# Eight buffers for normalised rows, and 30 instead of 28 expert weight blocks converted ahead, three of them during the output projection

## The chip, the cores and the metric

One Trainium2 chip, all 8 of its cores. The batch has four sequences; cores 2b and 2b + 1 share sequence b, each owning one half of its 2048 latent tokens (1024 tokens). The cores run the same program and do not wait for each other. The metric is the device time of one execution in microseconds, that of the slowest core.

## What is computed

One layer of a diffusion backbone. The parts that matter here, from the reference:

```python
mix = jnp.concatenate([ret, from_heads(att)], -1) @ w_o
h = layer_norm(DEEPNORM_ALPHA * x + mod_x[2][:, None] * mix, ln1_w, ln1_b)
y = moe(modulate(h, mod_x[3], mod_x[4]))
x_out = layer_norm(DEEPNORM_ALPHA * h + mod_x[5][:, None] * y, ln2_w, ln2_b)

def modulate(x, shift, scale):
    y = plain_norm(x) * (1.0 + scale[:, None].astype(F32)) + shift[:, None].astype(F32)
    return y.astype(x.dtype)
```

`ret` is a bidirectional retention over the own half, with states carried in from the other half and the context; `att` is multi-head latent attention over 2304 keys. `moe` picks for every token one of 4 groups and in it 2 of 8 gated experts (`silu(t @ w_gate) * (t @ w_up)`, weighted, `@ w_down`), each expert of 2048 x 512, 2048 x 512 and 512 x 2048 float32 weights. All weights come in as float32; the kernel multiplies in bfloat16.

## The kernel before, in words

Five programs run side by side, one for each engine, written out by hand in order, with semaphores between them: `pool_program`, `sync_program`, `tensor_program`, `scalar_program`, `vector_program`. A wait `e.wait_ge(...)` holds only the engine that it stands on, and everything behind it on that engine.

**Stages.** (1) Modulation, and normalising the other half. (2) The states stage: keys and values of the other half and the context in two groups of heads (`b_tile`), the sums over them (`b_states`), and meanwhile the own rows (`xno`, `own_transposes`). (3) Compressed keys and values (weights `wc`, waited for at L731). (4) Own projections for four pairs of heads, from `wkvD` and `wqg`, each loaded again when its last use is over. (5) Attention, 16 units, with the late modulation weights (`wlate`) beside it. (6) Output projection: 32 tiles n = 8 cb + t, for each column block cb of 512 columns the 8 row blocks t; tile n sums 16 products in PSUM bank n % 8 and needs `F1` of tile n - 8 from DVE. The weights `wo[cb % 2]` are loaded by POOL. Ahead of tile 16 stands the router's bias product in bank 5, which waits for `F1` of tile 13, and tile 21 waits until DVE has read it, after its tile 15. (7) First normalisation and the normalised rows. (8) Routing, on DVE with a few TensorE products. (9) The expert stage, 47 tiles: 32 experts, and after every second one an overflow tile that takes tokens beyond 128 for an expert. An overflow tile without tokens loads nothing. (10) Second normalisation and output.

**Output projection on DVE.** `projected(n)` is three instructions: `F1` (L1883, PSUM times the gate into `tmpo[n % 2]`), `F2` (L1887, adds `xr[n % 2]`, the 256 KB block of x, into `acc[t]`), and statistics (L1889). `xr` is loaded by SP (L597) in two buffers; load n waits for `F2` of tile n - 2. Just behind the first `xr` SP loads the two broadcast vectors `L1W` and `L1B` (1 MB each).

**The queues.** Every transfer that changes the number format is issued by POOL, so all weight loads go through POOL's queue (q0 in the profile), one behind the other. SP's queue (q1) carries plain loads: x, tables, `xr`, and the stores of the normalised rows to `h2d`. Both queues are served by the same 16 DMA engines.

**Conversions.** `cast(c)` (L406) copies one expert weight block, DRAM to DRAM, from float32 (4 MB) to a bfloat16 copy in `ewc` (2 MB); the list `CAST` says which. In the expert stage `load_static` takes a converted block from `ewc` (L483), else the float32 original (L485). Before the change 28 of 96 blocks are converted: all three of experts 3, 7, 11, 15, 19, 23, 27, 31 and 13, and the gate of expert 21. They are issued at fixed places of POOL's program: 2 after the states weights; 3 in the states stage, each when a block of the own rows has landed; 17 around the own projections; 6 in the attention.

**Normalised rows.** For row block t, ACT writes `nb[t % 3]` (L1413, "h2n"), TensorE transposes it ("Ft"), SP stores it to `h2d` (L603), from where the tokens of each expert are gathered. With three buffers ACT waits, for t of 3 and more, until block t - 3 is transposed and stored. `nb` lies at 139 to 151 KB, over `wo[0]`.

**The ring.** Five slots of 16 KB hold expert weight blocks; unit u = 3 n + kind uses slot u % 5 and waits until unit u - 5 has been used. Units 0 to 2 are issued when the output projection is done, units 3 and 4 (whose slots lie over `nb`, `L1B` and `L1W`) after all rows are transposed and stores 5, 6 and 7 have landed.

Of the kernel before, what the change touches and what calls it, by code (L numbers as in the profile page):

```python
# [11 lines left out]
AF = mybir.ActivationFunctionType  # L12
# [33 lines left out]
CAST = [(x, kind) for x in (3, 7, 11, 15, 19, 23, 27, 31, 13) for kind in range(3)] + [(21, 0)]  # L46
# [91 lines left out]
def program(known):  # L138
# [180 lines left out]
    nb = [tile("nb%d" % i, 139 + 4 * i, [2048]) for i in range(3)]  # L319
# [35 lines left out]
    with st:  # L355
# [3 lines left out]
        def pview(b, off, dims, parts=128):  # L359
# [6 lines left out]
                  "d_out", "d_h2_0", "d_h2_1", "d_h2_2", "d_y0", "d_y1", "d_xg0", "d_xg1", "d_cast"]  # L366
# [19 lines left out]
        def pool_program(e):  # L386
# [23 lines left out]
            for c in range(3):  # L410
                e.wait_ge(S["d_xo1"], at("d_xo1", "xo", 3 + 2 * c))
                cast(c)
# [54 lines left out]
            for cb in range(4):  # L467
                e.wait_ge(S["pe"], at("pe", "late", 14 + cb) if cb < 2 else at("pe", "F", cb - 2, 7))
                s = "d_wo%d" % (cb % 2)
                e.dma_start(out=row(wo[cb % 2], 8192), in_=laid_out(w_o, cb, 8192)).then_inc(S[s], up(s, "wo", cb, by=16))  # L470

# [56 lines left out]
            for t in (5, 6, 7):  # L528
                e.wait_ge(S["d_h2_%d" % (t % 3)], at("d_h2_%d" % (t % 3), "h2", t))
            load(1, 0)  # L530
            load(1, 1)
            e.wait_ge(S["pool"], at("pool", "xg0", 1))
# [23 lines left out]
        def sync_program(e):  # L556
# [44 lines left out]
            for t in range(8):  # L601
                e.wait_ge(S["act"], at("act", "h2n", t))
                e.dma_start(out=h2d.ap()[t * 128:(t + 1) * 128, :], in_=nb[t % 3][:, :]).then_inc(S["d_h2_%d" % (t % 3)], up("d_h2_%d" % (t % 3), "h2", t, by=16))  # L603
# [14 lines left out]
        def tensor_program(e):  # L618
# [431 lines left out]
            for t in range(8):  # L1050
                e.wait_ge(S["act"], at("act", "h2n", t))
                for half in range(2):
# [4 lines left out]
                    for k in range(8):  # L1057
                        kc = half * 8 + k
                        m = e.transpose(psb[2 * (t % 2) + half][:, k * 128:(k + 1) * 128], nb[t % 3][:, kc * 128:(kc + 1) * 128], ident[:, :])
# [65 lines left out]
        def scalar_program(e):  # L1125
# [268 lines left out]
            for i in range(12):  # L1394
# [12 lines left out]
                if 3 <= i < 11:  # L1407
                    t = i - 3
                    e.wait_ge(S["dve"], at("dve", "h2nmr", t))
                    if t >= 3:  # L1410
                        e.wait_ge(S["pe"], at("pe", "Ft", t - 3, 1))
                        e.wait_ge(S["d_h2_%d" % (t % 3)], at("d_h2_%d" % (t % 3), "h2", t - 3))
                    a(e.activation(out=nb[t % 3][:, :], in_=acc[t][:, :], func=AF.Identity, scale=STT[:, 60 + t, 3:4], bias=STT[:, 60 + t, 4:5]), "h2n", t)  # L1413
# [35 lines left out]
        def vector_program(e):  # L1449
# [474 lines left out]
            e.wait_ge(S["pe"], at("pe", "G", 7))  # L1924
            settle()
# [35 lines left out]

            for k, oh in enumerate((o_oh1, o_oh2)):
# [32 lines left out]
            r(e.tensor_tensor(out=SEL[:, 5, :], in0=SEL[:, 1, :], in1=SEL[:, 2, :], op=ALU.add), "til")  # L1995
# [266 lines left out]
```

## Time and profile before

| | us |
|---|---|
| three runs: median (lowest to highest) | 2670.93 (2656.18 to 2703.33) |
| the profiled execution | 2669.39 |
| its span, slowest core (core 4) | 2667.8 |
| spans of the other cores | 2587.9 to 2664.4 |
| granted TensorE clock, mean of a core | 0.829 to 0.838 |
| busy, core 4: TensorE products | 1681.2 (63%) |
| busy, DVE | 1131.4 (42%) |
| busy, ACT | 758.4 (28%) |
| weight queue q0 | 396.20 MB, 83.8% of the engines' span |
| SP's queue q1 | 59.02 MB, 6.6% |

The span goes from the first to the last instruction of a core; the profiled execution's own time is 1.6 us longer. "Busy" counts an engine's instructions in flight, so a high share does not make it the bound: the chain that ended last and the waits tell that. The times of stages on core 4: states from about 131, compressed keys from 345, own projections from 412, attention from 830, output projection from 1185 to 1298, routing from 1371, experts from 1411 to 2558. POOL, SP, ACT, DVE and PE in the rows are the engines; PEld is TensorE's loading of weights.

### The profile page before, as it was taken

To read this page: it belongs to the slowest core of one execution; us is meant where nothing else is said; L and a number is where in the kernel's file an instruction comes from. 1 tells how busy PE (TensorE), PEld (TensorE's weight loads), DVE (VectorE), ACT (ScalarE), POOL (GpSimd) and SP (SyncE) were. 2 spreads that over 40 slices of the span, in tenths; PEclk is the share of its full clock that TensorE was granted. 3 is DMA by queue.
4 is the path that set the end of the run, shared out by engine and by line. 5 is a ranking of instruction groups with operands and counts; after the bars stand their busy time and mean duration, and the time that the engine had idled before them with its cause. 6 is when DMAs were issued, how large, how long until landed. Compare 5 with 4: busy or idle time off the path is not lost.

```text
span 2667.8 us, 30028 instructions; the slowest of 8 cores (2587.9 to 2667.8 us)
## 1 busy us (share of the span) xinstructions
PE 1681.2 (63%) x9424; PEld 819.2 (31%) x9564; DVE 1131.4 (42%) x2401; ACT 758.4 (28%) x1593; POOL 255.6 (10%) x332
## 2 busy tenths in 40 slices
PE   1259977787777888889526435646664746565620
PEld 1224453334433443334223212313331323222210
DVE  4343523455546777775853212312231323122248
ACT  3413524344444555530341101111111111111113
POOL 0000000000001000000002111212211212111100
PEclk9569988899999999999757777878887878788765
DMA  8999899998899999965657999999999999999974
GB/s 216 174 184 129 146 157 114 134 119 118 123 116 164 136 148 140 148 147 134 114 147 135 232 174 167 216 177 214 228 213 173 219 186 223 166 242 177 212 289 203
DMA packets 58552, 457.15 MB, mean 171 GB/s; under 512 B 20512, under 2 KB 20512, under 8 KB 28448
## 3 DMA queue, kind: packets, MB, share of 16 engines
q0 software_dynamic: 45008, 396.20, 83.8%
q1 hardware_dynamic: 13392, 59.02, 6.6%
q8 instruction: 83, 1.36, 0.2%
q14 instruction: 69, 0.57, 0.1%
HBM read 909.48 MB, written 120.59 MB: 386 GB/s over the span
## 4 chain that ended last, share of the span: by engine, by line
PE 35%; DMA 33%; DVE 14%; issue 7%; ACT 5%; another core or an unknown queue 4%; DVEq 1%; SPq 0%; POOL 0%; ACTq 0%; POOLq 0%
DMA ring<-ewc 11%; PE ps L652 8%; DMA ring<-ew_gate 7%; PE ps L1106 5%; PE ps L1121 4%; DMA ring<-ew_down,oix 4%; PE ps L1039 3%; PE ps L1100 3%; DMA wada<-w_ada 2%; DVE rec L1825 2%; PE ps L1003 2%; PE ps L987 2%; DMA ring<-ew_up 2%; DMA wkvD<-w_own 2%
## 5 line engine op out<-in xcount | busy, mean ns | idle before, releaser
L1106 PE MATMUL ps<-ring,xgT 128*128 128x512 bf16 x752 | 231.1, 476 | 178.6 <-DMA ring<-ew_up 140.6
L1121 PE MATMUL ps<-ring,hidT 128*128 128x512 bf16 x705 | 201.2, 449 | 214.2 <-DMA ring<-ew_down 168.8
L2052 DVE TENSOR_TENSOR hid<-ps,sgt 128x512 bf16<-128x512 f32 x47 | 32.5, 691 | 633.8 <-PE ps L1106 633.8
L1424 ACT ACTIVATE xgT<-ps,modsT 128x128 bf16<-128x128 bf16 x376 | 136.2, 467 | 418.6 <-PE ps L1091 418.6
L1100 PE MATMUL ps<-ring,xgT 128*128 128x512 bf16 x751 | 189.5, 411 | 74.2 <-DMA ring<-ew_gate 46.3
L2063 DVE SCALAR_TENSOR_TENSOR yt<-ps,gsl,G 128x512 f32<-128x512 f32 x188 | 136.5, 746 | 202.6 <-PE ps L1121 198.2
L1378 ACT ACTIVATE pt<-ps 128x512 bf16<-128x512 f32 x288 | 165.4, 599 | 147.6 <-PE ps L987 123.6
L1432 ACT ACTIVATE sgt<-ps 128x512 f32<-128x512 f32 x47 | 28.1, 597 | 575.8 <-PE ps L1100 575.7
L1106 PEld LDWEIGHTS ps<-ring,xgT 128*128 128x128 bf16 x752 | 85.9, 117 | 321.4 <-issue 275.3
L1121 PEld LDWEIGHTS ps<-ring,hidT 128*128 128x128 bf16 x752 | 79.9, 112 | 320.4 <-issue 273.3
L1100 PEld LDWEIGHTS ps<-ring,xgT 128*128 128x128 bf16 x752 | 77.0, 104 | 181.7 <-issue 108.8
L652 PE MATMUL ps<-wkvD,xm_own 128*128 128x512 bf16 x499 | 123.3, 405 | 11.7 <-DMA wkvD<-w_own 9.0
L1843 DVE TENSOR_TENSOR sumd<-sumd,pt 128x512 f32<-128x512 f32 x176 | 121.8, 692 | 19.6 <-DVE sumd L1843 0.9
L986 PE MATMUL ps<-qnh,knh 128*128 128x512 bf16 x266 | 103.3, 388 | 33.3 <-DVE qnh L1808 16.5
L652 PE MATMUL ps<-wqg,xm_own 128*128 128x512 bf16 x496 | 123.0, 400 | 1.0 <-issue 0.2
L1039 PE MATMUL ps<-wo,mixT 128*128 128x512 bf16 x502 | 112.1, 384 | 5.6 <-DVE mixT L1828 5.1
L987 PE MATMUL ps<-qrT,kpeT 128*128 128x512 bf16 x279 | 109.5, 393 | 6.1 <-ACT pt L1378 3.2
L1003 PE MATMUL ps<-pt,vh 128*128 128x512 bf16 x288 | 110.7, 393 | 1.1 <-ACT pt L1378 0.8
L2043 DVE TENSOR_SCALAR xgT<-ps,modsT 128x128 bf16<-128x128 bf16 x376 | 98.5, 333 | 0.2 <-DVE gsl L2037 0.2
L1488 DVE TENSOR_TENSOR t1D<-ps,rr 128x256 f32<-128x256 f32 x64 | 27.2, 424 | 158.0 <-ACT vt L1261 90.9
L626 PE MATMUL ps<-sTb,wada 128*128 128x2 bf16 x512 | 15.7, 165 | 105.7 <-DMA wada<-w_ada 105.7
L652 PEld LDWEIGHTS ps<-wkvD,xm_own 128*128 128x128 bf16 x512 | 51.7, 104 | 72.4 <-issue 25.7
(380 smaller groups left out, 2631.4 us busy)
## 6 DMA issues: line engine op xcount, KB each, us to landing
ring<-ewc POOLq DMA_DIRECT2D x28, 2048.0 KB, 37.1
ring<-ew_up POOLq DMA_DIRECT2D x23, 2048.0 KB, 23.8
ring<-ew_down POOLq DMA_DIRECT2D x23, 2048.0 KB, 36.3
ring<-ew_gate POOLq DMA_DIRECT2D x22, 2048.0 KB, 18.7
wlate<-w_late POOLq DMA_DIRECT2D x16, 2048.0 KB, 23.2
ewc<-ew_gate POOLq DMA_DIRECT2D x10, 2048.0 KB, 38.3
ewc<-ew_up POOLq DMA_DIRECT2D x9, 2048.0 KB, 53.7
ewc<-ew_down POOLq DMA_DIRECT2D x9, 2048.0 KB, 37.0
```

Of the source, the lines that this page charges most:

```text
L652: m = e.matmul(ps[b][:, 0:n], lhsT=xm[src][:, kc, t * 128:(t + 1) * 128], rhs=w[:, kc, c0:c0 + n], start=(kc == 0), stop=(kc == 15))
L986: e.matmul(ps[b][:, :], lhsT=knh[h % 2][:, kt * 128:(kt + 1) * 128], rhs=qnh[h % 2][:, qb * 512:(qb + 1) * 512], start=True, stop=False)
L987: m = e.matmul(ps[b][:, :], lhsT=kpeT[:, kt * 128:(kt + 1) * 128], rhs=qrT[:, h, qb * 512:(qb + 1) * 512], start=False, stop=True)
L1003: m = e.matmul(ps[bO][:, :], lhsT=vh[h % 2][:, kt, :], rhs=p[:, :], start=(kt == 0), stop=(kt == 17))
L1039: m = e.matmul(ps[n % 8][:, :], lhsT=mixT[:, kc, t * 128:(t + 1) * 128], rhs=wo[cb % 2][:, kc, :], start=(kc == 0), stop=(kc == 15))
L1100: m = e.matmul(ps[2][:, :], lhsT=xgT[n % 2][:, kc, :], rhs=ring[r][:, kc, :], start=(kc == 0), stop=(kc == 15))
L1106: m = e.matmul(ps[3][:, :], lhsT=xgT[n % 2][:, kc, :], rhs=ring[r][:, kc, :], start=(kc == 0), stop=(kc == 15))
L1121: m = e.matmul(ps[5 + q % 3][:, :], lhsT=hidT[n % 2][:, fc, :], rhs=view(ring[r], fc * 2048 + nb_ * 512, [[1, 512]]), start=(fc == 0), sto ...
L1378: a(e.activation(out=PE_P[n % 8][:, :], in_=ps[E_BANK[("qk", u, kt)]][:, :], func=AF.Exp, scale=ATT_SCALE), "exp", u, kt)
L1424: a(e.activation(out=xgT[n % 2][:, kc, :], in_=psb[0][:, kc * 128:(kc + 1) * 128], func=AF.Identity, scale=modsT[:, 3, kc:kc + 1], bias=mo ...
L1843: v(e.tensor_tensor(out=s[:, :], in0=s[:, :], in1=p[:, :], op=ALU.add), "sum", u, kt)
L2063: v(e.scalar_tensor_tensor(out=yt[n % 2][:, c * 512:(c + 1) * 512], in0=ps[5 + q % 3][:, :], scalar=GSL[:, SLOT[n]:SLOT[n] + 1], in1=G2[:, ...
```

## The change

Four edits. `nb` gets eight buffers, one for each row block, so ACT no longer waits for a buffer; the new places lie over other tiles that are done by then, each with a wait for that tile's last reader, and DVE waits for the stores of the rows ahead of its own first writes over them. The third conversion of the states stage (c = 2) leaves it. Three conversions (c = 2, and the new 28 and 29, `up` and `down` of expert 21) are issued by POOL behind the second, third and fourth load of `wo`. The two early ring loads wait for the stores of rows 0 to 2, and POOL waits for the other five behind them.

```diff
-CAST = [(x, kind) for x in (3, 7, 11, 15, 19, 23, 27, 31, 13) for kind in range(3)] + [(21, 0)]
+CAST = [(x, kind) for x in (3, 7, 11, 15, 19, 23, 27, 31, 13) for kind in range(3)] + [(21, 0), (21, 1), (21, 2)]
...
-    nb = [tile("nb%d" % i, 139 + 4 * i, [2048]) for i in range(3)]
+    nb = [tile("nb%d" % i, kb, [2048]) for i, kb in enumerate((139, 143, 147, 203, 57, 61, 105, 109))]
...
-            for c in range(3):
+            for c in range(2):
                 e.wait_ge(S["d_xo1"], at("d_xo1", "xo", 3 + 2 * c))
                 cast(c)
...
                 e.dma_start(out=row(wo[cb % 2], 8192), in_=laid_out(w_o, cb, 8192)).then_inc(S[s], up(s, "wo", cb, by=16))
+                if cb:
+                    cast((2, 28, 29)[cb - 1])
...
-            for t in (5, 6, 7):
-                e.wait_ge(S["d_h2_%d" % (t % 3)], at("d_h2_%d" % (t % 3), "h2", t))
+            for t in range(3):
+                e.wait_ge(S["d_h2_%d" % t], at("d_h2_%d" % t, "h2"))
             load(1, 0)
             load(1, 1)
+            for t in range(3, 8):
+                e.wait_ge(S["d_h2_%d" % t], at("d_h2_%d" % t, "h2"))
...
                     t = i - 3
                     e.wait_ge(S["dve"], at("dve", "h2nmr", t))
-                    if t >= 3:
-                        e.wait_ge(S["pe"], at("pe", "Ft", t - 3, 1))
-                        e.wait_ge(S["d_h2_%d" % (t % 3)], at("d_h2_%d" % (t % 3), "h2", t - 3))
-                    a(e.activation(out=nb[t % 3][:, :], in_=acc[t][:, :], func=AF.Identity, scale=STT[:, 60 + t, 3:4], bias=STT[:, 60 + t, 4:5]), "h2n", t)
+                    if t == 0:
+                        e.wait_ge(S["pe"], at("pe", "F", 2, 7))
+                    if t == 3:
+                        e.wait_ge(S["dve"], at("dve", "wrs"))
+                    if t in (4, 5):
+                        e.wait_ge(S["dve"], at("dve", "F1", 31))
+                    if t in (6, 7):
+                        e.wait_ge(S["dve"], at("dve", "F2", 31))
+                    a(e.activation(out=nb[t][:, :], in_=acc[t][:, :], func=AF.Identity, scale=STT[:, 60 + t, 3:4], bias=STT[:, 60 + t, 4:5]), "h2n", t)
...
             e.wait_ge(S["pe"], at("pe", "G", 7))
+            e.wait_ge(S["d_h2_3"], at("d_h2_3", "h2"))
...
+            for t in (6, 7):
+                e.wait_ge(S["d_h2_%d" % t], at("d_h2_%d" % t, "h2"))
             for k, oh in enumerate((o_oh1, o_oh2)):
...
+            for t in (4, 5):
+                e.wait_ge(S["d_h2_%d" % t], at("d_h2_%d" % t, "h2"))
             v(e.tensor_tensor(out=ROW[:, :, :], in0=view(TB, T_CP1, [[0, 16], [1, 128]]), in1=view(SEL, 0, [[1, 16], [0, 128]]), op=ALU.is_equal), "ROW")
```

The rest follows from the names: eight semaphores `d_h2_0` to `d_h2_7` instead of three, and `nb[t]` for `nb[t % 3]` in the store and the transposes.

## Rows read from the trace of the kernel before

**Rows 1.** The page of the slowest core: its span.

```profile
span 2667.8 us, 30028 instructions; the slowest of 8 cores (2587.9 to 2667.8 us)
```

**Rows 2.** The chain that ended last, expert stage: start us, length us, what.

```profile
2084.59 35.81 DMA ring<-ewc
...
2143.48 46.70 DMA ring<-ew_up
...
2220.80 33.77 DMA ring<-ewc
...
2272.07 44.88 DMA ring<-ew_gate
...
2363.39 37.06 DMA ring<-ewc
```

**Rows 3.** Timeline of POOL, states stage: start us, us, line, transfer, idle before.

```profile
312.77 0.50 POOL L406 DMA_DIRECT2D ewc<-ew_down  x1 [26.51 <-PE ps L652]
...
337.62 0.53 POOL L419 DMA_DIRECT2D wkvD<-w_own  x1 [23.81 <-PE ps L687]
...
444.92 0.54 POOL L419 DMA_DIRECT2D wkvD<-w_own  x1 [103.50 <-PE ps L767]
```

**Rows 4.** DMA issues of 280 to 320 us: KB each, us to landing.

```profile
ewc<-ew_down POOLq DMA_DIRECT2D x1, 2048.0 KB, 22.5
wc<-w_ckp POOLq DMA_DIRECT2D x1, 1280.0 KB, 31.9
```

**Rows 5.** DMA issues of 440 to 480 us.

```profile
wkvD<-w_own POOLq DMA_DIRECT2D x1, 2048.0 KB, 44.5
ewc<-ew_down POOLq DMA_DIRECT2D x1, 2048.0 KB, 61.0
```

**Rows 6.** Timeline of PE: start us, us, line, operation, count, idle before.

```profile
345.41 10.55 PE L652 MATMUL ps<-wc,xm_oth 128*128 128x320 bf16 x64 [8.41 <-DMA wc<-w_ckp]
...
489.81 6.50 PE L652 MATMUL ps<-wkvD,xm_own 128*128 128x512 bf16 x16 [9.02 <-DMA wkvD<-w_own]
```

**Rows 7.** DMA of 399 to 441 us: queues (packets, MB, share).

```profile
q0 software_dynamic: 170, 4.52, 97.2%
q1 hardware_dynamic: 144, 0.52, 4.9%
...
GW<-ret_gn_w SPq DMA_DIRECT2D x1, 512.0 KB, 41.9
```

**Rows 8.** DMA issues of 1260 to 1280 us.

```profile
xr<-x_own SPq DMA_DIRECT2D x9, 256.0 KB, 2.6
```

**Rows 9.** Timeline of POOL around the output projection.

```profile
1173.20 0.53 POOL L470 DMA_DIRECT2D wo<-w_o  x1 [16.45 <-PE ps L987]
1215.06 0.53 POOL L470 DMA_DIRECT2D wo<-w_o  x1 [41.34 <-PE ps L1039]
```

**Rows 10.** DMA issues of 1160 to 1180 us.

```profile
wo<-w_o POOLq DMA_DIRECT2D x1, 2048.0 KB, 18.3
```

**Rows 11.** DMA issues of 1200 to 1220 us.

```profile
wo<-w_o POOLq DMA_DIRECT2D x1, 2048.0 KB, 14.5
```

**Rows 12.** Timeline of DVE, output projection and routing.

```profile
1197.41 0.69 DVE L1887 SCALAR_TENSOR_TENSOR acc<-xr,tmpo 128x512 f32<-128x512 f32 x1 [2.81 <-DMA xr<-x_own]
...
1229.94 0.69 DVE L1887 SCALAR_TENSOR_TENSOR acc<-xr,tmpo 128x512 f32<-128x512 f32 x1 [7.65 <-DMA xr<-x_own]
...
1238.65 0.67 DVE L1883 TENSOR_TENSOR tmpo<-ps,G 128x512 f32<-128x512 f32 x1
...
1371.53 0.46 DVE L1926 TENSOR_TENSOR LGT<-ps,brt 128x288 f32<-128x288 f32 x1 [9.86 <-PE ps L1047]
```

**Rows 13.** Timeline of PE from 1190 us.

```profile
1241.98 0.56 PE L1032 MATMUL ps<-wr,shh 128*128 128x36 bf16 x16
...
1242.79 55.41 PE L1039 MATMUL ps<-wo,mixT 128*128 128x512 bf16 x251
```

**Rows 14.** Timeline of ACT: the one wait for a stored row buffer.

```profile
1344.70 2.09 ACT L1413 ACTIVATE nb<-acc,stats 128x2048 bf16<-128x2048 f32 x1 [9.71 <-DMA h2d<-nb]
```

More of the change, by code:

```diff
@@ L365, in program @@
         names += ["d_wada%d" % i for i in range(4)] + ["d_xt%d" % i for i in range(8)] + ["d_xo0", "d_xo1", "d_late0", "d_late1", "d_wo0", "d_wo1", "d_xr0", "d_xr1",
-                  "d_out", "d_h2_0", "d_h2_1", "d_h2_2", "d_y0", "d_y1", "d_xg0", "d_xg1", "d_cast"]
+                  "d_out", "d_y0", "d_y1", "d_xg0", "d_xg1", "d_cast"]
+        names += ["d_h2_%d" % i for i in range(8)]
         names += ["d_ring%d" % i for i in range(5)] + ["d_yy%d" % i for i in range(8)]
@@ L602, in sync_program @@
                 e.wait_ge(S["act"], at("act", "h2n", t))
-                e.dma_start(out=h2d.ap()[t * 128:(t + 1) * 128, :], in_=nb[t % 3][:, :]).then_inc(S["d_h2_%d" % (t % 3)], up("d_h2_%d" % (t % 3), "h2", t, by=16))
+                e.dma_start(out=h2d.ap()[t * 128:(t + 1) * 128, :], in_=nb[t][:, :]).then_inc(S["d_h2_%d" % t], up("d_h2_%d" % t, "h2", by=16))
             e.wait_ge(S["pe"], at("pe", "up", NTILE - 1))
@@ L1058, in tensor_program @@
                         kc = half * 8 + k
-                        m = e.transpose(psb[2 * (t % 2) + half][:, k * 128:(k + 1) * 128], nb[t % 3][:, kc * 128:(kc + 1) * 128], ident[:, :])
+                        m = e.transpose(psb[2 * (t % 2) + half][:, k * 128:(k + 1) * 128], nb[t][:, kc * 128:(kc + 1) * 128], ident[:, :])
                     m.then_inc(S["pe"], up("pe", "Ft", t, half))
```

## The prediction, made before the change was run

> **What bounds the kernel now.** Read the page first: the profiled execution has a span of 2667.8 us on its slowest core [rows 1], 1.6 us under its own time of 2669.4; the median of the runs is 2670.9. The sum below is made against 2669.4 and moved by 1.5 us at the end.
>
> Then the chain that ended last, in order of time. In the expert stage almost every long piece is a load into the ring: TensorE has its tokens and waits for weights. The pieces shown each stand at the start of a pair of experts (two experts and their empty overflow tile, nine ring units of which three move nothing), so their distances are the price of a pair: 2143.48 - 2084.59 = 58.9 us for experts 18 and 19, 77.3 for 20 and 21, 51.3 for 22 and 23, 91.3 for 24 and 25 [rows 2]. Pairs 18/19 and 22/23 have three units converted beforehand, 20/21 has one, 24/25 none. The stage is paid per byte that the weight queue reads.
>
> Third, POOL's timeline of the states stage with its issues. The third conversion is issued at 312.77 and takes 22.5 us; the compressed-projection weights `wc` stand behind it and land after 31.9 us, at 345.2 [rows 3, 4]. TensorE has waited for them 8.4 us [rows 6]. The queue then stays full: the next key/value weights, issued at 444.92, land after 44.5 us, and TensorE waits 9.0 us for them [rows 3, 5, 6].
>
> Fourth, the output projection. TensorE runs a tile (16 products) in 55.41 / 16 = 3.46 us almost without a hole [rows 13]. DVE needs about 2.2 us a tile when its `xr` is there: four tiles from 1229.94 to 1238.65 [rows 12]. It is ahead on average, but `xr` comes through SP's queue in two buffers, and DVE stops wherever a weight load is in flight.
>
> **The change, part by part.** (a) Expert stage, two units more converted (21 up and down). A pair with three units converted costs (58.9 + 51.3) / 2 = 55.1 us [rows 2], pair 20/21 with one costs 77.3. The two others turn it into a pair like its neighbours, 22 us less. The bounds: 77.3 less the dearer neighbour, 58.9, is 18; two units at the price of the first one, 91.3 - 77.3 = 14 us each, are 28. I take **-21**, near the neighbours' mean. The loads follow one another on one queue and nothing hides them, so this reaches the end.
>
> (b) States stage, one conversion fewer. Its time leaves the queue ahead of `wc`, 22.5 us [rows 4]. Not all of it is gained: `wc` then lands near 320, while TensorE cannot take it before the states' sums at about 337 (345.41 - 8.41 [rows 6]), and the queue is empty until POOL issues the key/value weights at 337.62 [rows 3]. Those start at once and no longer behind `wc`, whose tail ran to 345.2. From there to 489.4 the queue is full without a break, so the landing at 489.4 moves by 345.2 - 337.6 = 7.6 us. TensorE's own two waits are 8.4 and 9.0 us, which caps the gain at 17. I take **-9**, just above what the queue gives, as SP's loads there lose a rival too; bounds 0 and -17. From 489.8 on weights and engines shift together.
>
> (c) Output projection, three conversions. POOL spends 0.5 us on each issue, which is nothing. What counts is the queue they fill and SP's loads beside it. Beside conversions alone SP's queue crawls [rows 7]: a load of 128 rows is 144 packets, 9 on each of 16 engines, and it took 41.9 us, while the weight queue moved 170, so one for one. A conversion then is 4 to 5 packets an engine in its 17 to 22 us (the one behind a key/value load landed 17.0 us after it: 445.5 + 61.0 - 444.9 - 44.5 = 17.1 [rows 3, 5]). `xr` has 128 rows too, 2.6 us in a quiet queue [rows 8]. Beside a conversion it needs more turns than the conversion has: it lands when the conversion is over. Beside a weight load it gets about one: the load issued at 1215.06 landed after 14.5 us, at 1229.6, and DVE, waiting 7.65 us for `xr`, went on at 1229.94 [rows 9, 11, 12].
>
> Lay this along the old clock. The second `wo` load lands at 1173.2 + 18.3 = 1191.5 [rows 9, 10]; DVE's second tile goes at 1197.41 [rows 12], after a burst of 6 us in which the two broadcast vectors and `xr` come through. Now a conversion follows at 1191.5, to about 1210, and the burst comes after it: second tile at 1215, 17 late. At 1215 the third `wo` is issued, as TensorE still has free banks; the next `xr` but one lands with it at 1230. The second conversion runs from 1230 to 1248 and holds the one after; TensorE, which needs bank n - 8, stands from about tile 13. DVE goes on at 1249, TensorE ends the second column block near 1261 instead of 1242, and only then is the last `wo` issued. At tile 16 the router's bias product uses bank 5 and waits for DVE's tile 13; before, that tile was read at 1238.65 and the product ran at 1241.98 [rows 12, 13], 3.3 us of slack. Now DVE has tiles 9 to 12 left at 1262, its `xr` for tile 12 lands with the last `wo` at 1276, so tile 16 starts near 1279: **37 us** late. The third conversion (1276 to 1294) stops DVE at tile 13; TensorE reaches tile 21, which waits for the bias read after DVE's tile 15, at 1296 and gets it at 1300: **+5**. Each restart runs one slow tile (6.50 us for 16 products after the wait at 489.81 against 3.46 [rows 6, 13]): **+3**. Sum **+45**. With conversions of 12 us the same walk gives +30, with 22 us +60. If SP's loads slipped through freely it would be 0.
>
> A page of the Trainium skill prices a transfer lower: "DMA: Bandwidth & Descriptors", section "Anatomy of one DMA", fits about 2 us plus bytes over 436 GB/s. For the 4.2 MB that a conversion reads that would be an estimate of 11.6 us. The trace disagrees (17.1 to 22.5 us [rows 4, 5]); by the page the whole sum would be 15 us lower. I keep the trace.
>
> (d) Eight row buffers. ACT's only wait for a stored buffer is 9.71 us, at row block 3 of 8 [rows 14]. The wait falls, but ACT's next work, the square of row 6, needs DVE's pass over that row, which is not sooner; ACT only comes in time for it, without the backlog of the skipped steps. What is left for the router sums at 1371.53 [rows 12] I put at a third of the wait: **-3**, bounds 0 and -9.7. The new waits of ACT (routing weights, last tile read) are for work that DVE, in order, has done before it gives the row's statistics. The new waits of DVE for stores (row block 3 ahead of `LGT`, blocks 6 and 7, then 4 and 5 further on) are hidden by the transposes and router products of the last rows; behind them stands the whole routing, then gather and first expert, so a late store would cost its lateness, for a store of twice an `xr`'s bytes in a quiet queue at most twice 2.6 us [rows 8]. POOL issues the two early loads after three stores instead of the last three; they fill a quiet queue: 0.
>
> Sum: -21 - 9 + 45 - 3 = **+12**, so 2669.4 + 12 = 2681, and 2683 beside the median.
>
> **The rivals.** *B, SP's loads slip through.* For it: average DMA use in this stage leaves room, and the stage was bound by TensorE. Against it: the queue beside conversions [rows 7] and the `xr` that landed with the weights [rows 11, 12]. Then (c) costs one conversion turn per `xr`, about 18 / 5 = 3.6 us against the tile's 3.46, perhaps +3 to +15; the total is -30 to -18, 2641 to 2653. It needs an `xr` to take one turn, not nine. The same page, section "Queues, rings and completion order", says that an engine changes rings only after a whole packet, typically 9 to 17 descriptors; by that rule the nine rows' worth of an `xr` would be a single packet and B would be the case.
>
> *C, slower by over 2%.* The turns are dear for SP in the whole block: each stop lasts two transfers, as the next `wo` is issued before DVE has emptied its `xr` backlog, and TensorE is bound by DVE until tile 31. It decides from +86 us in (c), about five conversions of 17.1 us where my walk counts two and a half. For it: the 41.9 us of the load beside conversions [rows 7] is more than two conversions. Against it: only two `xr` can queue, and the last `wo` is not issued until TensorE is through the block before it, which leaves a gap. Time 2725 to 2745.
>
> *D, the conversions save little.* The last units come no faster because scatters and gathers fill the queue: (a) -5, total +28, 2699. Against it: four pairs in line [rows 2].
>
> *E, faster by over 2%.* B with both waits of (b) gone, 28 us of (a) and all of (d): -28 - 17 - 10 = -55, 2616, just past the bound.
>
> **How the numbers follow.** My case (+30 to +60 in (c)) has 0.55, B 0.2, D 0.1, C 0.1, E 0.05. About 2%, 53 us, is what a measurement of this kernel can tell from no change. Mine, B and D lie inside: same 0.85; faster 0.05, slower 0.10. My case alone spans 2666 to 2700. The range takes in B from below and the upper end of mine with D, leaving out C and E: 2640 to 2710.
>
> **What would show it.** In the profile after: `wc` waited for less than 1 us and the second key/value weights landing near 480; the first tile of the output projection 9 us earlier; DVE waits of 15 us and more for `xr`, each ending as a conversion lands; the bias product over 30 us later from the first tile; TensorE's clock below full after the stops; no ACT wait for stores; pair 20/21 at 55 us. Wrong if `xr` lands in under 6 us beside a conversion, or if TensorE's 16 remaining tiles start within 10 us of their old distance from the first.

## The result, and the profile after

The changed kernel takes 2703.5 us in the median of five runs (2695.2 to 2741.1), the kernel before 2670.9 in five runs beside it (2655.5 to 2732.7). The ratio is 1.013, 95% interval [1.0101, 1.016]: slower by some 35 us, clear of no change, and inside the 2% that the prediction called the same. 2683 was forecast, 2640 to 2710 as its range; 2703.5 lies in it, 20 us above the forecast and 6.5 under its upper end. So the balance has to be taken apart.

In some executions the cores of one die are granted a lower clock and take longer (in the profiled one of the changed kernel cores 0 to 3, 0.770 to 0.790), so ratios and means leave such executions and cores out, medians do not, and all rows are of core 4, which has 0.829 on both sides. It was the slowest core before; its span went from 2667.8 us [rows 1] to 2691.9, +24.1. Where the rest up to the ratio's 35 us lies is taken up in the balance. From the cores view and, below, the page of core 4 of the changed kernel:

```profile
core 4: 2691.9 us, clock 0.829
```

```profile
q0 software_dynamic: 45168, 400.40, 83.3%
q1 hardware_dynamic: 13392, 59.02, 6.6%
```

Both queues are as busy as before, on average: where the time is cannot be read there. By stages of core 4 it can:

| us on core 4 | before | after | moved | predicted |
|---|---|---|---|---|
| first `wo` load issued | 1156.22 | 1155.73 | -0.5 | -9 (b) |
| from there to `LGT` | 215.3 | 259.7 | +44.4 | +45 - 3 (c, d) |
| from `LGT` to the last expert product | 1183.2 | 1165.5 | -17.7 | -21 (a) |
| the rest | 113.1 | 111.0 | -2.1 | 0 |
| span | 2667.8 | 2691.9 | +24.1 | +12 |

**States stage.** POOL's timeline of the changed kernel; the columns are start us, us, line, transfer, idle time before and what ended it. These rows answer to [rows 3]; the third of them there was at 444.92.

```profile
284.52 0.50 POOL L407 DMA_DIRECT2D ewc<-ew_up  x1 [28.83 <-DMA xt<-x_own]
286.61 0.54 POOL L415 DMA_DIRECT2D wc<-w_ckp  x1 [1.58 <-PE ps L657]
...
344.23 0.53 POOL L420 DMA_DIRECT2D wkvD<-w_own  x1 [57.08 <-PE ps L692]
...
438.21 0.54 POOL L420 DMA_DIRECT2D wkvD<-w_own  x1 [90.37 <-PE ps L772]
```

The DMA issues of 280 to 300 us, with KB each and us to landing, and the piece of the chain of waits that covers them (start, length, what):

```profile
ewc<-ew_up POOLq DMA_DIRECT2D x1, 2048.0 KB, 23.0
xt<-x_own SPq DMA_DIRECT2D x2, 1024.0 KB, 27.9
wc<-w_ckp POOLq DMA_DIRECT2D x1, 1280.0 KB, 32.9
```

```profile
292.33 28.68 DMA xt<-x_own
```

The removed conversion had held `wc` back as well: its wait for own-row block 7 stood ahead of `wc`'s issue. Without it `wc` is issued at 286.61 instead of 313.27, beside the loads of the own rows 6 and 7, which run through SP's queue. The last of them lands at 292.33 + 28.68 = 321.0 (309.8 before), just behind `wc` (286.61 + 32.9 = 319.5), TensorE has its states 6.6 us later, and `wkvD` goes out at 344.23 instead of 337.62 [rows 3].

PE's timeline (start, length, line, operation, idle before), which answers to the second row of [rows 6]:

```profile
489.00 4.98 PE L657 MATMUL ps<-wkvD,xm_own 128*128 128x512 bf16 x16 [15.01 <-DMA wkvD<-w_own]
```

TensorE came earlier to the second `wkvD` and waits 15.0 us for it instead of 9.0; it goes on at 489.0 against 489.8. The queue starts its full stretch at 344.23, with the first `wkvD`, where before it was `wc`'s tail to 345.2: 1 us earlier, and the landing moves by 0.8. Nothing was gained.

**Output projection.** POOL's timeline, answering to [rows 9], where the loads were issued at 1173.20 and 1215.06; the fourth was issued at 1242.69 there.

```profile
1172.70 0.53 POOL L471 DMA_DIRECT2D wo<-w_o  x1 [16.44 <-PE ps L992]
1173.22 0.51 POOL L407 DMA_DIRECT2D ewc<-ew_down  x1
1214.58 0.53 POOL L471 DMA_DIRECT2D wo<-w_o  x1 [40.86 <-PE ps L1044]
1215.11 0.51 POOL L407 DMA_DIRECT2D ewc<-ew_up  x1
1262.37 0.53 POOL L471 DMA_DIRECT2D wo<-w_o  x1 [46.75 <-PE ps L1044]
```

DVE's waits for `xr`, answering to [rows 12]:

```profile
1209.39 0.69 DVE L1897 SCALAR_TENSOR_TENSOR acc<-xr,tmpo 128x512 f32<-128x512 f32 x1 [18.73 <-DMA xr<-x_own]
1217.46 0.69 DVE L1897 SCALAR_TENSOR_TENSOR acc<-xr,tmpo 128x512 f32<-128x512 f32 x1 [5.99 <-DMA xr<-x_own]
1243.99 0.69 DVE L1897 SCALAR_TENSOR_TENSOR acc<-xr,tmpo 128x512 f32<-128x512 f32 x1 [22.28 <-DMA xr<-x_own]
...
1287.39 0.69 DVE L1897 SCALAR_TENSOR_TENSOR acc<-xr,tmpo 128x512 f32<-128x512 f32 x1 [20.97 <-DMA xr<-x_own]
...
1297.12 0.69 DVE L1897 SCALAR_TENSOR_TENSOR acc<-xr,tmpo 128x512 f32<-128x512 f32 x1 [7.65 <-DMA xr<-x_own]
```

The second of these rows is tile 1, the third tile 3, the fourth tile 12, the last tile 13.

And TensorE, answering to [rows 13]:

```profile
1246.22 15.60 PE L1044 MATMUL ps<-wo,mixT 128*128 128x512 bf16 x64 [18.37 <-DVE tmpo L1893]
1289.72 0.64 PE L1037 MATMUL ps<-wr,shh 128*128 128x36 bf16 x16 [27.90 <-DVE tmpo L1893]
1290.20 0.65 PE L1037 MATMUL ps<-wr,shl 128*128 128x36 bf16 x16
1290.68 54.63 PE L1044 MATMUL ps<-wo,mixT 128*128 128x512 bf16 x245
```

The chain of the profile reads in one sentence: a conversion follows a weight load, `xr` stands in SP's queue beside both (22.28 us), DVE has no x, TensorE has no free bank (18.37 us, then 27.90 at the router's bias product). That product runs at 1289.72, before it ran at 1241.98 [rows 13]: +47.7, and 18.4 + 27.9 = 46.3 us of it are the two waits. How slowly `xr` comes is seen in the DMA view of 1219 to 1243 us (queue, packets, MB, share), the stretch of the 22.28 us:

```profile
q0 software_dynamic: 173, 3.49, 95.3%
q1 hardware_dynamic: 140, 0.26, 5.0%
```

One `xr`, 0.26 MB in 140 packets, took these 24 us; the weight queue moved 173 packets and thirteen times the bytes. Cut into stretches of 3 us, the same view has 20 packets of `xr` beside 21 of the weight queue (1222 to 1225), then 26 beside 26, 24 beside 24 and 24 beside 25: nearly equal counts, as turns of one packet each give; and in 1243 to 1246, when the conversion runs out, SP's queue moves 105 beside 20. The windows view (PE busy, PEld, DVE, ACT, POOL, granted clock, DMA share, GB/s) shows what the stops do to the clock; the whole projection had 0.98 before.

```profile
1232.00:1290.00 58.00, 15.88 (x74) 6.89 (x75) 19.77 (x30) 0.00 (x0) 1.03 (x2) 0.65 0.78 138
1290.00:1350.00 60.00, 57.68 (x285) 26.02 (x281) 44.52 (x62) 6.65 (x10) 5.13 (x5) 0.97 0.31 84
```

The mean granted clock falls from 0.98 to 0.65 over the stretch of the stops and is back after it. In a finer cut it is 0.50, the lower of its two levels (1.2 GHz), from 1275 to 1289.7 us, where TensorE has been without a product since 1262; it is 0.80 over the first 10 us after the restart and 1.00 from then on.

**Routing and experts.** ACT's row at block 3 has no wait any more [rows 14], and `LGT` comes at 1415.42 instead of 1371.53 [rows 12], +43.9: 3.8 of the 47.7 us were given back behind the bias product.

```profile
1383.27 2.08 ACT L1423 ACTIVATE nb<-acc,stats 128x2048 bf16<-128x2048 f32 x1
```

```profile
1415.42 0.46 DVE L1937 TENSOR_TENSOR LGT<-ps,brt 128x288 f32<-128x288 f32 x1 [9.93 <-PE ps L1052]
```

The chain of waits in the expert stage, answering to [rows 2], with the start of one more pair ahead:

```profile
2125.07 37.46 DMA ring<-ewc
2185.57 37.58 DMA ring<-ewc
2246.21 38.09 DMA ring<-ewc
2301.52 45.62 DMA ring<-ew_gate
2390.67 38.12 DMA ring<-ewc
```

Pair 20/21 costs 2246.21 - 2185.57 = 60.6 us, against 77.3 before. Its neighbours cost 60.5 and 55.3, against 58.9 and 51.3: a part of what the pair gives goes back in them.

### The profile page after: what moved, and what is told of

It is laid out like the page before. It is cut to its first block, busy times and chain, and to the rows that moved or that the text cites. A ratio compares the mean times of both kernels' runs of the same rounds, so it can differ in the third digit from the quotient of the medians.

```text
span 2739.6 us, 30040 instructions; the slowest of 8 cores (2619.3 to 2739.6 us)
## 1 busy us (share of the span) xinstructions
PE 1829.6 (67%) x9424; PEld 864.3 (32%) x9564; DVE 1131.4 (41%) x2401; ACT 765.0 (28%) x1593; POOL 256.6 (9%) x334
## 4 chain that ended last, share of the span: by engine, by line
PE 41%; DMA 33%; DVE 9%; issue 6%; ACT 4%; another core or an unknown queue 4%; DVEq 0%; POOL 0%; SPq 0%; ACTq 0%; POOLq 0%
PE ps L657 14%; DMA ring<-ewc 12%; DMA ring<-ew_gate 9%; DMA xr<-x_own 5%; PE ps L1111 5%; PE ps L1126 4%; PE ps L1105 3%; PE ps L1008 2%; PE ps L992 2%; PE ps L991 2%; DMA wada<-w_ada 2%; DMA ring<-ew_down,oix 2%; DMA wkB<-w_states 1%; DMA yy<-y2d 1%
## 5 line engine op out<-in xcount | busy, mean ns | idle before, releaser
L1044 PE MATMUL ps<-wo,mixT 128*128 128x512 bf16 x502 | 141.3, 453 | 20.5 <-DVE tmpo L1893 13.3
L657 PE MATMUL ps<-wkvD,xm_own 128*128 128x512 bf16 x499 | 138.9, 442 | 2.6 <-ACT kpeT L1235 1.3
L657 PE MATMUL ps<-wqg,xm_own 128*128 128x512 bf16 x496 | 137.8, 436 | 1.4
L992 PE MATMUL ps<-qrT,kpeT 128*128 128x512 bf16 x279 | 122.0, 437 | 4.6 <-issue 2.9
L991 PE MATMUL ps<-qnh,knh 128*128 128x512 bf16 x266 | 115.8, 435 | 12.4 <-DVE qnh L1818 9.2
L1008 PE MATMUL ps<-pt,vh 128*128 128x512 bf16 x288 | 122.8, 437 | 1.0 <-ACT pt L1383 0.5
L1044 PEld LDWEIGHTS ps<-wo,mixT 128*128 128x128 bf16 x512 | 56.9, 112 | 104.0 <-issue 104.0
```

The lines of the kernel that those rows point to most:

```text
L657: m = e.matmul(ps[b][:, 0:n], lhsT=xm[src][:, kc, t * 128:(t + 1) * 128], rhs=w[:, kc, c0:c0 + n], start=(kc == 0), stop=(kc == 15))
L991: e.matmul(ps[b][:, :], lhsT=knh[h % 2][:, kt * 128:(kt + 1) * 128], rhs=qnh[h % 2][:, qb * 512:(qb + 1) * 512], start=True, stop=False)
L992: m = e.matmul(ps[b][:, :], lhsT=kpeT[:, kt * 128:(kt + 1) * 128], rhs=qrT[:, h, qb * 512:(qb + 1) * 512], start=False, stop=True)
L1008: m = e.matmul(ps[bO][:, :], lhsT=vh[h % 2][:, kt, :], rhs=p[:, :], start=(kt == 0), stop=(kt == 17))
L1044: m = e.matmul(ps[n % 8][:, :], lhsT=mixT[:, kc, t * 128:(t + 1) * 128], rhs=wo[cb % 2][:, kc, :], start=(kc == 0), stop=(kc == 15))
```

## The experiments

Three groups ran, each on one chip with the kernel before beside it: e1 to e4; e6 to e9; e10 to e13. Chips differ by some 15 to 17 us in total time (the kernel before has medians of 2669.2, 2654.0 and 2652.1 us there), so ratios are to the kernel before of the same group. The first two columns of the table are means over the eight cores of each profiled execution (six for e3, four for the changed kernel; the row of before has its same four, cores 4 to 7); the standard error of a mean is 1.3 to 3.4 us for the first column and 0.1 to 1.8 for the second, 4.2 for e9 and 2.9 for e8, in each of which the third `wo` was issued late on some cores. The second column hardly depends on the chip: 255.9 for e6 beside 256.1, 202.1 for e13 beside 202.1 on e8's cores 4 to 7.

| | first `wo` issued | to `LGT` | median us | ratio |
|---|---|---|---|---|
| before | 1153.2 | 214.4 | 2670.9 | |
| the change | 1151.9 | 256.1 | 2703.5 | 1.013 [1.0101, 1.016] |
| e1 buffers alone | 1153.9 | 209.7 | 2668.3 | 1.0007 [0.9988, 1.0026] |
| e2 none in output | 1152.0 | 210.4 | 2681.0 | |
| e3 `wc` gated | 1145.5 | 256.3 | 2691.5 | 1.0095 [1.0071, 1.012] |
| e4 x by SP, 8 loads | 1153.8 | 240.1 | 2683.9 | 1.0024 [0.9984, 1.0064] |
| e6 short rows | 1145.6 | 255.9 | 2675.8 | 1.0125 [1.0063, 1.0187] |
| e7 x ahead | 1145.3 | 215.2 | 2644.2 | 0.9997 [0.9958, 1.0035] |
| e8 two conversions | 1140.9 | 206.6 | 2646.1 | 0.9947 [0.9904, 0.999] |
| e9 third after ring | 1141.8 | 215.2 | 2646.6 | 1.0007 [0.9958, 1.0056] |
| e10 gate and x ahead | 1139.4 | 216.2 | 2637.7 | 0.9948 [0.9918, 0.9978] |
| e11 one in output | 1145.9 | 227.5 | 2651.4 | |
| e12 third in states | 1145.6 | 202.0 | 2623.7 | 0.9899 [0.9858, 0.9941] |
| e13 as e8 | 1140.1 | 202.1 | 2631.2 | 0.9913 [0.9883, 0.9943] |

**e1: the eight buffers alone**, conversions as before.

```diff
-CAST = ... + [(21, 0), (21, 1), (21, 2)]
+CAST = ... + [(21, 0)]
...
+            for c in range(3):
...
-                if cb:
-                    cast((2, 28, 29)[cb - 1])
```

> The eight row buffers alone, conversions placed and numbered as before the change (28, three of them in the states stage). Theory: ACT's wait of 9.7 us for a stored row is gone, but the router sums come only about 3 us sooner, so 3 us less than before: 2668. Rival: the whole wait reaches the end, 10 us less: 2661. Second rival: the new waits of DVE for stores bite, and it is no faster or slower than before.

From the first `wo` to `LGT` 209.7 us against 214.4 before (213.2 over all eight cores of before): 3.5 to 4.7 us are the buffers' share, which the total does not show, [0.9988, 1.0026].

**e2: the change without the three conversions of the output projection**; expert 21 keeps its gate alone, and block (3, down) stays float32.

```diff
-                if cb:
-                    cast((2, 28, 29)[cb - 1])
```

> The changed kernel without the three conversions of the output projection; down of expert 3 and up and down of expert 21 are read as float32, so 27 blocks are converted. Theory (the conversions in the output projection hold the loads of x): from the first to the last tile of the output projection 113 us again, router sums near 1369, the pair with expert 3 about 14 us dearer than before and the rest as before; the states stage as in the changed kernel. Total near 2671 + 14 - 3 = 2682. Rival (something else lengthens the projection, its clock or the shifted states stage): projection still over 140 us and the total near 2703 + 20 + 14.

The stretch is 210.4 us, as in e1. So the conversions there, and nothing else of the change, cost 256.1 - 210.4 = 46 us. The total is higher than e1's, though: the two executions that can be compared took 2674.3 and 2679.6 us, in the mean 8.6 over e1's 2668.3. The block left in float32 makes the expert stage longer, by 4.5 us in the mean of the cores and 11.8 on core 4 (1193.8 against 1182.0), and the states stage gives next to nothing (1152.0 against 1153.9).

**e3: the change with `wc` held until the last own rows have landed.**

```diff
+            e.wait_ge(S["d_xo1"], at("d_xo1", "xo", 7))
```

> The changed kernel, and POOL waits for the last own rows of x before it issues the compressed-projection weights. Theory (in the changed kernel these weights, issued 26 us sooner, take the place of the removed conversion beside the last two row loads, which land 11 us later and hold the states' sums): last rows land near 310, the first key/value weights are issued near 337 and the second land near 481, the output projection starts 8 us sooner, total 2695. Rival (the saved time is lost to other cores' traffic or was never on the path): output projection starts within 2 us of the changed kernel's, total 2703.

POOL's timeline of e3, core 4, and its DMA issues of 280 to 330 us:

```profile
312.53 0.54 POOL L416 DMA_DIRECT2D wc<-w_ckp  x1 [26.30 <-DMA xt<-x_own]
336.49 0.54 POOL L421 DMA_DIRECT2D wkvD<-w_own  x1 [23.42 <-PE ps L693]
...
432.35 0.54 POOL L421 DMA_DIRECT2D wkvD<-w_own  x1 [92.15 <-PE ps L773]
```

```profile
xt<-x_own SPq DMA_DIRECT2D x2, 1024.0 KB, 19.1
wc<-w_ckp POOLq DMA_DIRECT2D x1, 1280.0 KB, 11.6
```

The own rows land in 19.1 us instead of 27.9. `wc` takes 11.6 instead of 32.9, as in the change it stood in its queue behind the conversion issued at 284.52, which landed at 307.5. The first `wo` comes 8.4 us before e1's, 6.5 before e2's (errors near 2.6 us), and the ratio falls from 1.013 to 1.0095, some 9 us where 8 were expected; the two intervals overlap. The other two groups show the same with less: 1139.4 to 1141.8 with the gate, 1145.3 to 1145.9 without (e12 left aside, which has the third conversion there).

**e4: x not in 32 blocks through two buffers but in 8 loads of 1 MB, by SP, straight into the accumulators.**

```diff
+            for t in range(8):
+                e.dma_start(out=acc[t][:, :], in_=x_own.ap()[t * 128:(t + 1) * 128, :]).then_inc(S["d_ac%d" % t], 16)
...
-                s = "d_xr%d" % (n % 2)
-                e.wait_ge(S[s], at(s, "xr", n))
-                settle()
-                v(e.scalar_tensor_tensor(out=block, in0=xr[n % 2][:, :], scalar=ALPHA, in1=tmpo[n % 2][:, :], op0=ALU.mult, op1=ALU.add), "F2", n)
+                if cb == 0:
+                    e.wait_ge(S["d_ac%d" % t], 16)
+                settle()
+                v(e.scalar_tensor_tensor(out=block, in0=block, scalar=ALPHA, in1=tmpo[n % 2][:, :], op0=ALU.mult, op1=ALU.add), "F2", n)
```

> The changed kernel with all conversions where they are, but x is loaded by rows into the accumulators, eight loads of 1 MB ahead of the output projection, in place of the 32 blocks in two buffers. Theory (the loss is DVE waiting for blocks of x that need nine turns each beside the conversions): 72 turns in place of 288, all taken before the second conversion, so the projection takes 113 to 118 us, no DVE wait for x after the first block of tiles, and the rows of the normalisation lose their waits of 5 and 4 us too; total near 2703 - 48 - 8 = 2647, below the kernel before. Rival (the conversions slow the weight loads or the engines' access to memory themselves): projection still over 140 us.

A miss: DVE's timeline, core 4.

```profile
1212.93 0.69 DVE L1892 SCALAR_TENSOR_TENSOR acc<-acc,tmpo 128x512 f32<-128x512 f32 x1 [21.40 <-DMA acc<-x_own]
...
1231.37 0.69 DVE L1892 SCALAR_TENSOR_TENSOR acc<-acc,tmpo 128x512 f32<-128x512 f32 x1 [10.47 <-DMA acc<-x_own]
1257.89 0.69 DVE L1892 SCALAR_TENSOR_TENSOR acc<-acc,tmpo 128x512 f32<-128x512 f32 x1 [24.45 <-DMA acc<-x_own]
```

A quarter as many loads with four times the bytes starve as before, a load of 128 rows at a time: 24.45 us for the fifth, beside the third `wo` and the second conversion. After 1268 us DVE has no more waits for x, and that is all that was gained (240.1 against 256.1). So the two buffers were not the cause; whether SP's queue was is what e7 asks.

**e6: the change, the conversions written as 512 rows of 2048 elements.**

```diff
-                e.dma_start(out=laid_out(ewc, c, 8192), in_=laid_out(ew[KINDS[kind]], x, 8192)).then_inc(S["d_cast"], up("d_cast", "cast", c, by=16))
+                e.dma_start(out=bass.AP(ewc, c * 128 * 8192, [[2048, 512], [1, 2048]]), in_=bass.AP(ew[KINDS[kind]], x * 128 * 8192, [[2048, 512], [1, 2048]])).then_inc(S["d_cast"], up("d_cast", "cast", c, by=16))
```

> The changed kernel, every conversion written as 512 rows of 2048 elements in place of 128 rows of 8192; same bytes. Theory (both queues take turns packet for packet, and a conversion has only about 5 packets on an engine): if shorter rows give more and shorter packets, a block of x gets its nine turns inside a conversion, DVE waits under 10 us at a time, and the output projection takes about 125 us in place of 163: total near 2670. If the packet count of a conversion stays at about 80 in all, nothing changes: 2703. Rival (bytes decide, not turns): more packets but the same waits of about 20 us.

255.9 us, no change. In 42 us of the own projections, nearly all conversions (393 to 435), the weight queue moved 161 packets, against 170 in as long a stretch before [rows 7]: the shape in the program did not change the packets. So this run says nothing for or against the turns; what speaks for them are the equal packet counts above, and e4, where four times the bytes in as many packets took as long.

**e7: x loaded by POOL itself, in e4's eight loads, ahead of the first conversion, all three conversions kept.** SP keeps only `L1W` and `L1B`.

```diff
+                if cb == 1:
+                    e.wait_ge(S["pe"], at("pe", "pv", 15, 17))
+                    e.wait_ge(S["dve"], at("dve", "sumlo", 15))
+                    for t in range(8):
+                        e.dma_start(out=acc[t][:, :], in_=x_own.ap()[t * 128:(t + 1) * 128, :]).then_inc(S["d_ac%d" % t], 16)
...
+                if cb in ORD:
+                    cast(ORD[cb])
```

> The changed kernel, x loaded by rows into the accumulators as in the last experiment, but by POOL, in the weights' own queue ahead of the first of the three conversions. All three conversions stay behind the loads of the output projection's weights. Theory (the loads of x were held by the turns): x is there 20 us after the second weight load, at about 1212, no DVE wait for x after the first tiles; the conversions then delay only the next weight loads, by 2 us and 6 us; projection 113 + 8 = 121 us, total near 2703 - 42 - 9 = 2652. Rival (the conversions hold the projection through memory or the weight loads): projection over 140 us, total over 2680.

215.2 us against 255.9 for e6 on the same chip: 41 of the 46 us are gone though the same three conversions run. DVE's longest wait for x, core 4:

```profile
1173.55 0.69 DVE L1895 SCALAR_TENSOR_TENSOR acc<-acc,tmpo 128x512 f32<-128x512 f32 x1 [4.27 <-DMA acc<-x_own]
```

That shows the cause: x standing in SP's queue beside the conversions, not the conversions' bytes or their delay of TensorE's weights. Of the 41 us, 16 came with e4's loads alone, still in SP's queue; the other 25 came with the queue and the place ahead of the first conversion, which changed together and are not told apart. What is left over e1, 5.5 us, is of the size of TensorE's wait for the third `wo` at the bias product, 5.35 us on core 4.

**e8 and e13: as e7, with the gate of e3, and only two conversions (28 and 29, behind the third and fourth `wo`: `ORD = {2: 28, 3: 29}`); block (3, down) stays float32.**

```diff
-                if cb:
-                    cast((2, 28, 29)[cb - 1])
+                if cb in ORD:
+                    cast(ORD[cb])
```

> As the one before, and POOL waits for the last own rows before the compressed-projection weights; of the three conversions only those of expert 21 stay, behind the third and fourth weight load; down of expert 3 is read as float32. Theory: projection 113 us and no wait but for the first blocks, against the kernel before: states -9, waits for x in the normalisation -10, buffers -3, experts -21 + 14: total near 2642. Rival (gains overlap or are eaten by the ring loads): 2660.

> The version with two conversions in the output projection (28 and 29), the third (3, down) left out, wc gated, x ahead, beside the two others on one chip. My theory: 0.992 to 0.997, as measured before (0.9947). If the third conversion in the output projection costs its 8 us and gives them back in the expert stage, the version with all 30 and both repairs is equal to it within 0.3%.

0.9947 and 0.9913, both with intervals below 1, e13 a little under what was expected of it. 202.1 us in the stretch is 7.6 less than e1: with x ahead even the kernel before's own waits for `xr` [rows 12] are gone.

**e9: as e8, the third conversion issued behind the first three ring loads.**

```diff
             load(0, 2)
+            cast(2)
```

> As the one before, and the conversion of down of expert 3 is issued behind the first three ring loads, in the stretch in which the weight queue was idle before (1344 to 1371 us). Theory: it costs nothing in the queue, but the stores of the normalised rows stand beside it, and the routing waits for the fourth of them, up to 7 us; experts -14: total 2642 - 14 + 7 = 2635. Rival (the stores come through): 2628. Other rival (the stores and with them the gather lose the whole 18 us): 2646.

DVE's timeline, core 4:

```profile
1350.82 0.46 DVE L1937 TENSOR_TENSOR LGT<-ps,brt 128x288 f32<-128x288 f32 x1 [19.01 <-DMA h2d<-nb]
...
1372.96 0.76 DVE L1976 TENSOR_TENSOR OHk<-RT 128x256 f32<-128x256 f32 x2 [15.22 <-DMA h2d<-nb]
```

Here the conversion stands beside SP's stores of the normalised rows (30.9 us to landing), and DVE's new wait for the store of block 3 becomes the bound, 19.0 us. Its next one, for blocks 6 and 7, adds 15.2 us behind `LGT`, outside the second column; both waits stand on all eight cores, at 13.6 to 26.0 and 12.3 to 23.3 us. The expectation had only the first, at up to 7 us. It is the same starvation on another tensor; 1.0007.

**e10: all 30 conversions where the change has them, with both repairs** (the diffs of e3 and e7).

> All 30 blocks converted and eight row buffers, as in the change, with both repairs: the load of wc waits for the last own rows, and POOL loads the eight row blocks of x straight into the accumulators ahead of the first of the three conversions of the output projection. My theory (two separate causes: wc beside the own-row loads costs about 9 us at the first tile, SP's x loads starved beside conversions cost about 48 us): both gains add up, wo(0) to LGT about 210 us as with x ahead alone (210.4), first tile some 9 us earlier than there, ratio to the kernel before 0.992 to 0.996. Rival (the gate's 9 us are absorbed later, because the queue of the attention is full anyway): 1.000 as with x ahead alone.

The gains add up, 0.9948, but the stretch is 216.2 us, not 210. PE's timeline, core 4:

```profile
1239.40 0.64 PE L1036 MATMUL ps<-wr,shh 128*128 128x36 bf16 x16 [12.62 <-DMA wo<-w_o]
```

Now it is the weight queue itself that is full: x, conversion and `wo(2)` stand in line, that load lands after 39.3 us, and TensorE waits 12.6 us. The stretch is 14 us over e13's: that is the price of the conversion behind the second `wo` even when x does not starve.

**e11: the change with one conversion in the output projection**, c = 2 behind the second `wo`; expert 21 keeps its gate alone.

```diff
-                if cb:
-                    cast((2, 28, 29)[cb - 1])
+                if cb == 1:
+                    cast(2)
```

> The changed kernel with one conversion in the output projection instead of three (c = 2 behind the second wo load; expert 21 has its gate alone converted, 28 in all). My theory (TensorE has eight banks, so one stop of DVE by about 18 us is mostly hidden, and the cost comes from the second and third stops): wo(0) to LGT 218 to 226 us, where the kernel before has 215, and the changed one 260. Rival (each conversion costs the same, a third of the 48 us): 229 to 233 us. One look; the time itself near 2685.

227.5 us in the mean of the cores (221.6 to 235.1), one profiled execution: between my range and the rival's, with 229.0 on core 4 at the rival's edge. One conversion costs 227.5 - 209.7 = 18 us, about its own length, and three cost 46. So the eight banks of TensorE hid little or nothing of the first one. PE's timeline, core 4:

```profile
1212.44 10.52 PE L1044 MATMUL ps<-wo,mixT 128*128 128x512 bf16 x48 [2.24 <-DVE tmpo L1893]
1240.30 0.64 PE L1037 MATMUL ps<-wr,shh 128*128 128x36 bf16 x16 [17.34 <-DVE tmpo L1893]
```

The single conversion pushed DVE back, the third `wo` found the backlog, and the bias product waits 17.3 us for tile 13.

**e12: as e13, with the third conversion left in the states stage**, as before the change: all 30 converted, two of them in the output projection.

```diff
-            for c in range(2):
+            for c in range(3):
```

> All 30 converted, c = 2 left in the states stage as before the change, 28 and 29 behind the third and fourth wo load, x loaded ahead of them by POOL. My theory (removing the third conversion of the states stage gives 9 us if wc stays gated): the first tile comes some 9 us later than with both repairs, wo(0) to LGT about 203 us as with two conversions (202.2), so the two even out: ratio 0.995 to 0.999. Rival (the place in the states stage is free): wo(0) as early as with the gate, ratio 0.990 to 0.993.

The lowest ratio of all, 0.9899 [0.9858, 0.9941], some 27 us under the kernel before. The first `wo` does come 5.5 us later than e13's, as my theory had it, and the stretch is 202.0; its ratio was expected at 0.995 to 0.999 and came out lower, just below its rival's 0.990 to 0.993. The expert stage gives 3.6 us back (mean of the cores). e12 and e13 overlap in their intervals, so which of the two is better stays open. Both have lower ratios than e10, by intervals that overlap its own; both are faster than the kernel before by about 1%.

## Why the prediction was right, and where not

**(a) Expert stage, -21: mechanism right, somewhat too large.** Core 4 gained 17.7 us. The pair 20/21 lost 16.7, not 22, and its neighbours became 1.6 and 4.0 us dearer. The mis-sized term is the price of the pair as "a pair like its neighbours": the neighbours' price isn't fixed. Over cores 4 to 7 the gain is 12.7 us; the metric goes by the slowest.

**(b) States stage, -9: this step failed.** "Its time leaves the queue ahead of `wc`" was right, "SP's loads there lose a rival too" was not: the conversion also carried the wait that kept `wc` away from those loads. I had taken `wc` and, behind it, the first `wkvD` to be issued where they were. `wc` moved 26.7 us forward and took the conversion's place as the rival; the own rows landed 11 us later, and `wkvD` was issued 6.6 us later. What followed the queue from there on was right: it is full, and the landing moves with its start, by 0.8 us here. The sign "`wc` waited for less than 1 us" came true all the same, which shows how little it said. e3, with one wait more, brings the first `wo` forward by 8.4 us against e1 on its chip, the size that was predicted, and by 4 to 6 us in the other groups. By the change as it stands it was 0.5.

**(c) Output projection, +45: right in place, cause and sum, with errors that cancel, so the sum's closeness is in part luck.** 256.1 - 210.4 = 46 us. The walk put tile 16 37 us late and 8 more behind it; measured were 47.7 at tile 16 and nothing more behind it. Up to the last `wo` the walk holds: DVE went on at 1244 (1249 in the walk), and that load was issued at 1262.37 (1262). But the `xr` awaited there came at 1287.39 and not at 1276: the last `wo` landed after 20.5 us and not 14.5 [rows 11], and `xr` another 4.5 us later, beside the third conversion. So tile 16 lost the 11 us more. The third conversion did stop DVE at tile 13, as in the walk, until 1297.12. But TensorE, later by now, comes to tile 21 only near 1308 (1290.68 and five tiles of 3.4 us), when the bias has been read at 1302.89: the walk's +5 is 0. Of the +3 for slow restarts 1.8 us are seen, at the first (15.60 us for four tiles against 3.46 each), and none at the second, whose sixteen tiles take 54.63 us against 55.41. The first conversion costs 18 us (e11), the two others 46 - 18 = 28, 14 each, where one conversion is 17.1 us long in the prediction's terms. For that length the DMA issues of e10 give nearly the same: `ewc<-ew_up` landed at 1200.22 + 56.5 = 1256.7, `wo` just ahead of it at 1199.70 + 39.3 = 1239.0, 17.7 us for one conversion. By the Trainium skill, "DMA: Bandwidth & Descriptors", section "Anatomy of one DMA", the estimate was 11.6 us; the measured 17.7 decides.

**(d) Eight buffers, -3: right.** e1 shows 3.5 (eight cores against eight).

**The balance.** Predicted +12, measured +24.1 on core 4 of the traces, 33 us in the medians and 35 by the ratio: the direction was right, the size two to three times too small. The 12 us between +12 and +24 are 8.5 of (b), 3.3 of (a) and 2.4 of (c) and (d), less 2.1 behind the experts. For the other 9 us the core spans of all executions help. Over the four of the changed kernel that enter the ratio, core 4 has a mean of 2693.9 us and core 0 of 2698.8; over eleven of the kernel before, beside e1 to e4, 2663.5 and 2661.5. That is +30 and +37: the traced pair shows 6 us too little for core 4, and the metric goes by the slower of the two, now mostly core 0. In which stage core 0 loses more, no trace here shows. That 2703.5 lies in the range at all is partly luck: the upper end was made for dearer conversions in (c) and a smaller gain in (a), and the failed (b) used it up.

**The rivals.** B (SP's loads slip through, one turn each) is refuted by [rows 7]'s counterpart above, 140 packets of `xr` beside 173 of weights in 24 us and nearly equal counts in its stretches of 3 us, and by e4. By the Trainium skill, "DMA: Bandwidth & Descriptors", section "Queues, rings and completion order", a whole packet, typically of 9 to 17 descriptors, passes before an engine changes rings; by that rule the rows of an `xr` on one engine would have come at once. This trace disagrees for these loads: they come row by row, 10 to 26 packets in every 3 us from 1222 to 1243. C (+86) was not reached: two stops of TensorE, not one for each conversion. D is partly true, 3 us of it. The theories of my own that fell in the runs are that fewer, larger loads get through in time (e4), that TensorE's banks hide most of the first stop (e11), and that e12's later start shows in its total.

## What to carry to other kernels

A background transfer on one queue is not free when its bytes fit: ask which small loads of another queue run beside it, count their packets, and expect them to land when the bulk is over. Here the remedy was to put those loads, as eight of 1 MB, into the same queue ahead of the bulk transfer (e7: 41 of 46 us). And a removed instruction takes its waits with it: look at what is issued next behind it, and what that will now run beside.

## What the runs showed that I had not expected

- Beside the weight queue SP's load of 128 rows takes as long whether its rows hold 2 KB or 8 KB: `xr` of 256 KB 26.6 us (issued from 1212 to 1232 us in the changed kernel), in e4 the fifth accumulator load of 1 MB lets DVE go on 26.5 us after the fourth (1231.37 to 1257.89).
- The weight load suffers little from SP's loads beside it: an early `wc` (1.3 MB) takes the two own rows from 19.1 to 27.9 us, but it landed itself 12.0 us after the conversion ahead of it, against 11.6 alone (the change and e3).
- Plain loads that POOL issues ahead of a conversion come through in order: in e7, on core 4, eight times 1 MB are issued from 1158.1 us on and DVE has the last of them at 1196.5, while the conversion behind them lands 49.1 us after its issue.
